# Splitting numerators and denominators of both heads into full tiles in an attention stage

## The edit

The numerators of both heads go into one tile `num` of 128 partitions and the denominators into another, `den`. Four additions of 64 partitions replace one of 128 partitions by 1,024 elements. ACT runs one logarithm and one exponential over 128 partitions, issued ahead of the exponential of group `end + 3` instead of behind it. One multiplication replaces two, and it walks its output in memory order instead of its inputs. POOL issues a tile's store first and then scales one block of `ret_wo`, instead of scaling all eight ahead of the first store.

```diff
-    b.sum = k.bufs(2, [128, 2, NT], F32)
-    b.rc = k.bufs(2, [128, NT], F32)
+    b.num = k.bufs(2, [128, NT], F32)
+    b.den = k.bufs(2, [128, NT], F32)
...
+def attn_added(b):
+    out, n = [], 0
+    for u in b.units:
+        n += 1 if u[0] == "wide" else 4
+        out.append(n)
+    return out
...
 def attn_pe(k, b, e):
+    ac_at = attn_added(b)
...
         if j == 0 and u >= 2:
-            e.wait_ge(b.ac, u - 1)
+            e.wait_ge(b.ac, ac_at[u - 2])
...
     def logs(u):
         n = b.tn[u]
-        sm, rc = b.sum[n % 2], b.rc[n % 2]
-        e.wait_ge(b.ac, u + 1)
-        if n >= 2:
-            e.wait_ge(b.dv, 2 * (n - 1))
-        e.activation(out=rc[0:64, :], in_=sm[64:128, 0, :], func=AF.Ln).then_inc(b.lg, 1)
-        e.activation(out=rc[64:128, :], in_=sm[0:64, 1, :], func=AF.Ln).then_inc(b.lg, 1)
-        e.wait_ge(b.lg, 3 * n + 2)
-        e.activation(out=rc[:], in_=rc[:], func=AF.Exp, scale=-1.0).then_inc(b.lg, 1)
-
+        den = b.den[n % 2]
+        e.wait_ge(b.ac, ac_at[u])
+        e.activation(out=den[:], in_=den[:], func=AF.Ln).then_inc(b.lg, 1)
+        e.wait_ge(b.lg, 2 * n + 1)
+        e.activation(out=den[:], in_=den[:], func=AF.Exp, scale=-1.0).then_inc(b.lg, 1)
+
+    ac_at = attn_added(b)
     late = {b.end[u] + AHEAD + 1: u for u in b.tiles}
     for i in range(len(b.groups) + AHEAD + 2):
+        if i in late:
+            logs(late[i])
         if i < len(b.groups):
...
             e.activation(out=b.pt[i % NPT][:, :, 0:w], in_=k.psum[:, 2 * (i % 2):2 * (i % 2) + 2, 0:w],
                          func=AF.Exp, scale=0.125).then_inc(b.ex, 1)
-        if i in late:
-            logs(late[i])
...
     def divide(u):
         n = b.tn[u]
-        sm, rc, out = b.sum[n % 2], b.rc[n % 2], b.out[n % 2]
-        e.wait_ge(b.lg, 3 * n + 3)
+        num, den, out = b.num[n % 2], b.den[n % 2], b.out[n % 2]
+        e.wait_ge(b.lg, 2 * n + 2)
         if n >= 2:
             e.wait_ge(b.o_st[n % 2], 16 * (n // 2))
-        for hh in range(2):
-            rows = slice(64 * hh, 64 * hh + 64)
-            e.tensor_tensor(out=out[rows, :].rearrange("p (m r) -> p r m", r=16),
-                            in0=sm[rows, hh, :].rearrange("p (r m) -> p r m", r=16),
-                            in1=rc[rows, :].rearrange("p (r m) -> p r m", r=16), op=ALU.mult).then_inc(b.dv, 1)
-
+        e.tensor_tensor(out=out[:].rearrange("p (m r) -> p m r", r=16), in0=num[:].rearrange("p (r m) -> p m r", r=16),
+                        in1=den[:].rearrange("p (r m) -> p m r", r=16), op=ALU.mult).then_inc(b.dv, 1)
...
             if n >= 2:
-                e.wait_ge(b.dv, 2 * (n - 1))
-            e.tensor_tensor(out=b.sum[n % 2][:].rearrange("p a (r m) -> p a r m", r=16),
-                            in0=b.acc[:, :, :, 32 * at:32 * at + 32],
-                            in1=banks.rearrange("p a (r m) -> p a r m", r=16), op=ALU.add).then_inc(b.ac, 1)
+                e.wait_ge(b.dv, n - 1)
+
+            for hh in range(2):
+                for low in range(2):
+                    src = slice(64, 128) if low else slice(0, 64)
+                    dst = b.num if hh == low else b.den
+                    rows = slice(64 * hh, 64 * hh + 64)
+                    e.tensor_tensor(out=dst[n % 2][rows, :].rearrange("p (r m) -> p r m", r=16),
+                                    in0=b.acc[src, hh, :, 32 * at:32 * at + 32],
+                                    in1=banks[src, hh, :].rearrange("p (r m) -> p r m", r=16),
+                                    op=ALU.add).then_inc(b.ac, 1)
...
 def attn_pool(k, b, e):
-    for oc in range(8):
-        s = oc % 2
-        e.wait_ge(b.w_ld[s], 16 * (oc // 2 + 1))
-        if oc >= 2:
-            e.wait_ge(b.w_st[s], 16 * (oc // 2))
-        e.tensor_tensor(out=b.wsb[s][:], in0=b.wsf[s][:],
-                        in1=k.gng.rearrange("p (a o) -> p a o", o=1).broadcast_to([128, 16, 128]),
-                        op=ALU.mult).then_inc(b.ws, 1)
-        e.wait_ge(b.ws, oc + 1)
-        e.dma_start(out=b.W["r_wo"][oc], in_=b.wsb[s][:]).then_inc(b.w_st[s], 16)
-    for u in b.tiles:
-        n, (_, c, t, _) = b.tn[u], b.units[u]
-        e.wait_ge(b.dv, 2 * n + 2)
+
+    for n, u in enumerate(b.tiles):
+        _, c, t, _ = b.units[u]
+        e.wait_ge(b.dv, n + 1)
         e.dma_start(out=b.W["abT"][c * 128:(c + 1) * 128, t * NT:(t + 1) * NT],
                     in_=b.out[n % 2][:]).then_inc(b.o_st[n % 2], 16)
+        if n < 8:
+            s = n % 2
+            e.wait_ge(b.w_ld[s], 16 * (n // 2 + 1))
+            if n >= 2:
+                e.wait_ge(b.w_st[s], 16 * (n // 2))
+            e.tensor_tensor(out=b.wsb[s][:], in0=b.wsf[s][:],
+                            in1=k.gng.rearrange("p (a o) -> p a o", o=1).broadcast_to([128, 16, 128]),
+                            op=ALU.mult).then_inc(b.ws, 1)
+            e.wait_ge(b.ws, n + 1)
+            e.dma_start(out=b.W["r_wo"][n], in_=b.wsb[s][:]).then_inc(b.w_st[s], 16)
```

More of the change, by code:

```diff
@@ L577, in attn_dve @@
             if u and b.units[u - 1][0] == "tile":
-                e.wait_ge(b.ac, u)
+                e.wait_ge(b.ac, ac_at[u - 1])
             e.tensor_copy(out=b.acc[:, :, 4 * q4:4 * q4 + 4, 128 * h:128 * h + 128],
```

## The computation

```python
DILATED = ((128, 1), (512, 4), (2048, 16))     # (window, dilation)

def dilated_attention(q, k, v):                # (8, 8 heads, 4096, 64)
    outs, lses = [], []
    for window, dil in DILATED:
        ...
        o, lse = banded_causal_attention(split(q), split(k), split(v), window // dil)
        ...
    wts = jax.nn.softmax(jnp.stack(lses), axis=0)
    return jnp.sum(wts[..., None] * jnp.stack(outs), axis=0)
```

## The kernel as it stood

| what | value |
|---|---|
| time, median of 3 runs | 4137.15 us (4131.98 to 4394.23) |
| the profiled execution: its time | 4126.86 us |
| the profiled execution: span of its slowest core | 4125.3 us |
| span of all cores | 4101.0 to 4125.3 us |
| mean granted TensorE clock of the slowest core | 0.967 |
| busy share of the span: PE, DVE, ACT, POOL | 90%, 63%, 52%, 6% |

### Profiler output for the unedited kernel

The page is one execution under the profiler, slowest core; times in us unless marked ns, Lnnn a source line. Parts: engine busy times, 40 slices in busy tenths (PEclk is TensorE's granted clock), DMA queues, the critical chain, the costliest instruction groups (busy, mean ns, idle before and its releaser), DMA issues.

```text
span 4125.3 us, 67568 instructions; the slowest of 8 cores (4101.0 to 4125.3 us)
## 1 busy us (share of the span) xinstructions
PE 3730.5 (90%) x19323; PEld 1720.8 (42%) x19654; DVE 2595.5 (63%) x3806; ACT 2139.8 (52%) x4122; POOL 254.9 (6%) x481
## 2 busy tenths in 40 slices
PE   4989868588999899997899999999995999999999
PEld 1433434333444344443444444444442444444444
DVE  2544457666666566663666667666663876677774
ACT  3555557555555555562444444444443766566663
POOL 1000120000000000000011111111100000000000
PEclk9999989899999999998999999999998999999999
DMA  7398452355557764545666666656653454555544
GB/s 150 85 144 147 146 147 78 99 166 186 184 165 230 204 215 155 210 156 173 218 197 209 192 207 210 219 187 212 192 167 120 164 182 166 184 199 192 190 163 160
DMA packets 275952, 719.03 MB, mean 174 GB/s; under 512 B 21712, under 2 KB 83408, under 8 KB 264528
## 3 DMA queue, kind: packets, MB, share of 16 engines
q1 hardware_dynamic: 253216, 600.10, 44.8%
q0 software_dynamic: 22384, 114.60, 11.8%
HBM read 699.18 MB, written 120.59 MB: 199 GB/s over the span
## 4 chain that ended last, share of the span: by engine, by line
PE 77%; DMA 8%; DVE 5%; issue 5%; ACT 4%; SPq 1%; POOL 0%; DVEq 0%; ACTq 0%; another core or an unknown queue 0%; POOLq 0%
PE ps L782 26%; PE ps L762 14%; PE ps L1102 10%; PE ps L1112 5%; PE ps L229 5%; PE ps L1093 5%; PE ps L751 3%; DMA abT<-sb 2%; DMA sb<-ffn_dn_b 2%; PE ps L1149 1%; PE ps L1139 1%; PE ps L499 1%; DMA sb<-xT 1%; PE ps L519 1%; ACT sb L553 1%
## 5 line engine op out<-in xcount | busy, mean ns | idle before, releaser
L782 PE MATMUL ps<-sb,sb 128*128 128x512 bf16 x5522 | 1251.0, 382 | 34.7 <-DVE sb L859 21.6
L872 DVE SCALAR_TENSOR_TENSOR sb<-sb,sb,sb 128x512 f32<-128x512 f32 x1408 | 986.2, 746 | 441.5 <-ACT sb L826 428.7
L782 PEld LDWEIGHTS ps<-sb,sb 128*128 128x128 bf16 x5632 | 552.0, 98 | 709.5 <-issue 54.1
L825 ACT ACTIVATE sb<-ps 128x512 f32<-128x512 f32 x704 | 419.5, 596 | 784.0 <-PE ps L782 762.7
L762 PE MATMUL ps<-sb,sb 128*128 128x512 bf16 x2760 | 632.1, 383 | 14.5 <-DMA sb<-ffn_dn_b 10.9
L826 ACT ACTIVATE sb<-ps,sb 128x512 f32<-128x512 f32 x704 | 482.4, 685 | 0.0
L1102 PE MATMUL ps<-sb,sb 128*128 128x512 bf16 x1992 | 476.4, 379 | 2.7
L762 PEld LDWEIGHTS ps<-sb,sb 128*128 128x128 bf16 x2816 | 276.9, 98 | 352.6 <-issue 27.0
L229 PE MATMUL ps<-sb,sb 128*128 128x512 bf16 x1253 | 295.6, 385 | 25.3 <-DVE sb L335 20.1
L1208 ACT ACTIVATE sb<-sb 128x512 bf16<-128x512 f32 x254 | 159.2, 628 | 248.8 <-DVE sb L1294 248.4
L1102 PEld LDWEIGHTS ps<-sb,sb 128*128 128x128 bf16 x2048 | 192.0, 98 | 206.3 <-issue 0.8
(11 more groups left out here) (111 smaller groups left out, 3556.1 us busy)
## 6 DMA issues: line engine op xcount, KB each, us to landing
sb<-ffn_up_b SPq DMA_DIRECT2D x352, 512.0 KB, 4.5
sb<-ffn_dn_b SPq DMA_DIRECT2D x128, 704.0 KB, 6.2
sb<-r_wvg_b SPq DMA_DIRECT2D x64, 1024.0 KB, 6.6
sb<-xT SPq DMA_DIRECT2D x16, 2048.0 KB, 14.9
sb<-rope SPq DMA_DIRECT2D x64, 512.0 KB, 7.2
sb<-r_wqk_b SPq DMA_DIRECT2D x128, 256.0 KB, 5.7
sb<-r_wo SPq DMA_DIRECT2D x128, 256.0 KB, 3.4
ffn_up_b<-ffn_up_f POOLq DMA_DIRECT2D x44, 512.0 KB, 11.1
```

The source lines that it names most:

```text
L782: mm = e.matmul(pp[:], f.wub[n % 3][:, kc, half * 128:half * 128 + 128], f.xnb[t % 2][:, kc, :], start=kc == 0, stop=kc == 7)
L825: e.activation(out=ub[:, half, 2:NT + 2], in_=pp[:], func=AF.Copy).then_inc(f.au, 1)
L872: e.scalar_tensor_tensor(out=y[:, half, :], in0=ub[:, half, tap:tap + NT], scalar=k.ffn_cw[:, f.layer, ch, tap:tap + 1], in1=y[:, half, :] ...
```

## Measured

Run time went up by 0.93%.

The changed kernel takes 4169.34 us (median of 5 runs, 4163.11 to 4184.97), against 4137.15 us before. The ratio is 1.0093, with a 95% interval of 1.0069 to 1.0117, so the change costs about 38 us (0.0093 x 4137; the two medians differ by 32).

The account below looks back on a forecast made before the run. The prediction took PE and ACT to set the pace of steady tiles together, with DVE off that path. Its terms, -14 - 9 + 34 = +11 us, gave 4148 us, expected between 4100 and 4200 us.

Parts of the forecast that it names:

- The tile's chain: In steady tiles, logs wait for four additions and delay the exponential: about 8.1 us a tile, 34 us over 21 tiles.
- the strongest way to land slower: PE idles about 2.7 us in every tile; if its clock falls, a tile takes 10.3 us, about 4225 us in all.
- The first pair: Stores no longer wait behind POOL's scaling: the 25.2 us wait goes, counted as 14 us gained, the pair's own loss included.
- a delay of the second pair's V loads: SP loads that V only when the sixth block is scaled, now at a tile's pace, so 14 us gained, not 25.
- The ends of the pairs: Where short units queue behind DVE, two divisions of 2.4 us become one: about 3 us at each of three ends, 9 us.
- The forecast of +11: Sum over the kernel of -14 for the first pair, -9 at the ends and +34 in the last three pairs' tiles.

## Afterwards

### Why the prediction was near, and what it mis-sized

**The outcome and its main cause.** The change costs 0.9% (4169.34 against 4137.15 us), and the main cause is that ScalarE's logs were put ahead of an exponential which TensorE needs, while they wait for additions that became longer. With everything else of the change kept and only these logs (a logarithm and an exponential for each tile of 512 positions) put back behind that exponential, the kernel took 4104.18 us, 0.9919 of before (95% interval 0.9892 to 0.9946), and the attention stage 329.7 us instead of 387.3. The forecast was 4148 us, within 2%, in a range of 4100 to 4200 us, so direction and range held and the loss was 38 us where 11 were forecast.

**The tile's chain: right, and its clock left out of the sum.** The forecast followed the chain from the additions over logs and exponentials to TensorE and gave 8.1 us a tile, 1.6 us more than before. At the full clock a tile measures 8.30 us for 6.52 us, because the four additions end after 2.84 us and not 1.22 us, ScalarE sits idle for 2.5 us of that, and TensorE's wait grows from 1.06 to 2.85 us. The step that missed is the clock: the sum kept it at full speed, and the text named its fall only as the strongest way to land slower, for whole tiles at the lower level, at 10.3 us each. (Its figure for that case, 4225 us, is also off by its own terms: 106 instead of 45 us on top of 4148 gives 4209.) The clock fell for a part of nearly every tile: of 168 steps from one tile to the next, on eight cores in the last three pairs, 165 had some time at the lower level, and a step took 9.29 us on average; the three at the full clock took 8.30 us. The second pair's tiles took 66.0 us on one core at a mean granted clock of 0.84, and at medians over the cores the three pairs took 19.2 to 19.9 us more each, 58.7 us and not 34. Of these about 37 us are the longer wait (3 x 7 x 1.78), and the other 21 us go with the clock; this split is an estimate.

**The clock follows TensorE's waits.** Four kernels show it, each with the same work per pair:

| kernel | TensorE's wait in seven tiles | mean clock | seven tiles | steps with some lower clock, of 168 |
|---|---|---|---|---|
| before | 7.4 us, longest 1.1 | 1.00 | 45.6 us | 1 |
| changed, logs put back behind | 10.7 us, longest 1.6 | 1.00 | 48.9 us | 22 |
| before, with only the logs moved ahead | 13.2 us, longest 2.0 | 0.97 | 52.9 us | 83 |
| changed | 19.3 us, longest 2.9 | 0.84 | 66.0 us | 165 |

The first three columns of numbers are one pair on one core each, the last is over all eight cores and the last three pairs. Over these the pairs' mean clocks ranged from 0.99 to 1.00, 0.96 to 1.00, 0.91 to 0.97 and 0.84 to 0.89.

A clock of 0.84 is a mix of two levels, as the eight value matmuls behind the waits show, which take 0.62 or about 1.03 us in the changed kernel. The Trainium skill, page "TensorE: Matmul & The Clock Gate", section "What's actually happening", names two states, 1.2 GHz for an idle array and 2.4 GHz for a busy one; the trace agrees, in that matmuls before the wait of 2.85 us go at the upper pace and those behind it at the lower. That the lower clock is caused by the waits is read from these four rows; no run filled the waits and left the rest alone.

**The order and the additions need each other for the whole loss.** The kernel before with only its logs moved ahead, and so with the old single addition, took 381.1 us of stage for 350.0 (two runs, 4160.05 and 4164.17 us), and 1.2 us a tile more in the last three pairs. The changed additions with the logs left behind the exponential cost only 0.5 us a tile (49.0 for 45.6 us in seven). Together they cost 2.8 us a tile, more than 0.5 and 1.2 added up. Two log operations a tile instead of three saved ScalarE 0.63 us of work, and the wait ahead of them (2.5 us) took more than that.

**The first pair: too hopeful.** The forecast took 14 us off for the end of a 25.2 us wait for a store in the first pair, less a delay of the second pair's V loads and with the first pair's own loss from the logs counted in. The first pair's tiles gained 12.0 us, and the step behind them lost 9.6 us, so 2.4 us are left. The delay was foreseen and is shown: SyncE issues those loads behind the weights, and with half of the scaling moved to the second pair the step fell to 24.6 us, from 41.0 on the same four cores. Most of the missing 12 us is again the pace of the tiles, 64.7 / 7 = 9.2 us here for the 8.1 forecast, or 8 us in seven. With the logs put back behind the exponential, tiles and step together took 93.5 us (48.9 and 44.6) for 106.9 before, 13.4 less. Put into the kernel before by itself, the new order of stores and scaling was worth nothing: 0.9992 of before (0.9977 to 1.0008), the tiles 17.7 us shorter and the step 19.7 us longer. There two divisions beside a scaling took 8.07 us instead of 4.71, so a tile took 9.3 us for another reason, on VectorE.

**The ends of the pairs: right, and worth more.** Where a pair ends, VectorE's division delays the short units behind it. One division of 1.13 us stands for two of 2.35 us each. Three ends were to give 9 us, and gave 5.6, 6.9 and, at the end of the stage, 4.8 us: 17.3 us. The forecast had let two divisions of 2.4 us become one; the new one takes a quarter of the old two, not half.

**The sum.** +58.7 in the last three pairs, -2.4 around the first, -17.3 at the ends and -0.4 ahead of the first addition make +38.6 us, beside +37.3 us for the stage. The forecast of +11 missed 25 us in the last three pairs and 12 us around the first, and 8 us of gain at the ends, so it fell 28 us short of the sum of the parts, and 21 us short of the median.

### What to carry to other kernels

When an operation on an in-order engine is moved ahead of another, look up when its input is ready. A shorter operation that waits there blocks everything behind it, and the price is read from the path of the bottleneck engine, not from the busy times of the engines beside it, which fell here (VectorE from 2595.5 to 2529.2 us, ScalarE from 2139.8 to 2119.9 us). If the bottleneck is TensorE, price its new wait twice: the wait itself, and the matmuls behind it at the lower clock. When a stall is removed by spreading work out, ask what stood behind that work in another engine's queue: here the next pair's loads did, and they took back four fifths of the gain.

### What the hardware showed that was not expected

The same multiplication took VectorE half as long in another order. With an output in steps of 16 bf16 elements, 64x512 took 2.35 us; with the output in memory order and both inputs strided instead, 128x512 took 1.13 us. No run changed the output's order and the inputs' one at a time.

VectorE's division is held behind a GpSimd multiplication that began first. In the kernel before with only stores put ahead of scaling, two divisions took 4.71 us alone and 8.07 us beside a GpSimd operation of 3.62 us that began just ahead of them. The addition, with one input in PSUM, is not held, and a division that began first is not either. Both are in the timeline of the kernel before:

```profile
501.64 7.57 DVE L568 TENSOR_TENSOR sb<-sb,sb 64x512 bf16<-64x512 f32 x2
...
516.86 1.22 DVE L587 TENSOR_TENSOR sb<-sb,ps 128x1024 f32<-128x1024 f32 x1
```

```profile
501.90 5.10 POOL L601 TENSOR_TENSOR sb<-sb,sb 128x2048 bf16<-128x2048 f32 x1 [2.11 <-DMA r_wo<-sb]
...
516.25 3.60 POOL L601 TENSOR_TENSOR sb<-sb,sb 128x2048 bf16<-128x2048 f32 x1 [2.92 <-DMA r_wo<-sb]
```

The addition at 516.86 us lies wholly under a scaling and takes its 1.22 us. The first division, from 501.64 us, kept 2.35 us, the scaling that began behind it took 5.10 us, and the second division 5.18 us. The Trainium skill, page "SBUF — State Buffer", section "Who interferes with whom", says that a VectorE instruction with two SBUF inputs contends with a GpSimd instruction that reads SBUF, and one with at most one, outside the modes that use two ports, does not; the trace agrees, with 3.36 us more for 3.62 us of GpSimd work. In the changed kernel the scaling starts after the division, and the divisions take 1.10 to 1.20 us.
